# Sums over partitions for the modulation: one fp32 product against a split accumulator in single-pass products

**Trace summary.** The page is one execution under the profiler, slowest core; times in us unless marked ns, Lnnn a source line. Parts: engine busy times, 40 slices in busy tenths (PEclk is TensorE's granted clock), DMA queues, the critical chain, the costliest instruction groups (busy, mean ns, idle before and its releaser), DMA issues.

```text
span 3492.9 us, 41870 instructions
## 1 busy us (share of the span) xinstructions
PE 3424.5 (98%) x15760; PEld 2822.4 (81%) x15760; DVE 2244.0 (64%) x2053; ACT 1395.4 (40%) x1077; POOL 478.5 (14%) x293
## 2 busy tenths in 40 slices
PE   8999999999999999999998999999999999999997
PEld 7888888878887888788777888888888888888886
DVE  7664546788877887764575493445666655555555
ACT  6343433343333333433544334444333333333332
POOL 0000005200000000100000287663000000000000
PEclk9999999999999999999999999999999999999999
DMA  7555557788888887644444456777666565555552
GB/s 266 194 185 185 189 191 253 295 315 314 323 298 305 313 315 288 233 181 143 160 182 170 172 216 219 235 234 270 222 223 230 197 223 203 203 196 201 204 199 89
DMA packets 148932, 789.14 MB, mean 226 GB/s; under 512 B 14316, under 2 KB 47356, under 8 KB 61656
## 3 DMA queue, kind: packets, MB, share of 16 engines
q1 hardware_dynamic: 85680, 610.47, 48.2%
q0 software_dynamic: 25840, 145.80, 11.4%
q10 hardware_dynamic: 37312, 31.46, 2.8%
HBM read 751.96 MB, written 35.71 MB: 226 GB/s over the span
## 4 chain that ended last, share of the span: by engine, by line
PE 89%; DVE 5%; ACT 3%; issue 3%; DMA 1%; DVEq 0%; ACTq 0%; SPq 0%; POOLq 0%
PE ps L1744 27%; PE ps L1746 27%; PE ps L1745 27%; PE ps L1772 2%; ACT hi L530 2%; PE ps L2235 2%; DVE adaacc L1259 1%; DMA adaraw<-in_w_ada 1%; DVE lo L993 1%; PE ps L1938 1%; DVE y L1674 0%; PE ps L1874 0%; PE ps L1851 0%; PE ps L2060 0%; DVE hTl L1001 0%
## 5 line engine op out<-in xcount | busy, mean ns | idle before, releaser
L530 ACT CAST hi<-raw 128x2048 fp32r<-128x2048 f32 x576 | 1100.0, 1910 | 1861.5 <-PE ps L1746 1847.7
L993 DVE TENSOR_TENSOR lo<-raw,hi 128x2048 fp32r<-128x2048 f32 x500 | 1145.1, 2291 | 876.0 <-ACT hi L530 862.8
L1744 PE MATMUL ps<-hi,hTh 128*128 128x512 f32 x3008 | 1189.7, 396 | 4.5 <-DVE hTl L1001 4.5
L1746 PE MATMUL ps<-hi,hTl 128*128 128x512 f32 x3008 | 1173.5, 390 | 0.0
L1745 PE MATMUL ps<-lo,hTh 128*128 128x512 f32 x3008 | 1172.6, 390 | 0.0
L1744 PEld LDWEIGHTS ps<-hi,hTh 128*128 128x128 f32 x3008 | 566.2, 188 | 127.3 <-issue 8.6
L1746 PEld LDWEIGHTS ps<-hi,hTl 128*128 128x128 f32 x3008 | 565.5, 188 | 119.1
L1745 PEld LDWEIGHTS ps<-lo,hTh 128*128 128x128 f32 x3008 | 566.2, 188 | 113.2
L1744 PE MATMUL ps<-hi,pactTh 128*128 128x512 f32 x1024 | 403.0, 394 | 7.5 <-DVE pactTl L1667 4.6
L1746 PE MATMUL ps<-hi,pactTl 128*128 128x512 f32 x1024 | 399.8, 390 | 0.0
L1745 PE MATMUL ps<-lo,pactTh 128*128 128x512 f32 x1024 | 399.5, 390 | 0.0
(11 more groups left out here) (347 smaller groups left out, 2279.7 us busy)
## 6 DMA issues: line engine op xcount, KB each, us to landing
raw<-in_w_peer SPq DMA_DIRECT2D x256, 1024.0 KB, 4.8
raw<-in_w_ffn SPq DMA_DIRECT2D x132, 1024.0 KB, 6.3
adaraw<-in_w_ada POOLq DMA_DIRECT2D x96, 1024.0 KB, 6.8
raw<-in_w_first SPq DMA_DIRECT2D x88, 1024.0 KB, 4.8
raw<-in_w_second SPq DMA_DIRECT2D x72, 1024.0 KB, 4.8
raw<-in_w_merge SPq DMA_DIRECT2D x28, 1024.0 KB, 5.6
w_scratch<-wst ACTq DMA_DIRECT2D x32, 512.0 KB, 3.3
wc<-w_scratch POOLq DMA_DIRECT2D x32, 512.0 KB, 4.7
```

The costliest lines, as they stand in the source:

```text
L530: nc.scalar.copy(hi[:, s, :], raw[:, s, :]).then_inc(hi_done, 1)
L993: V.tensor_tensor(lo[:, s, :], raw[:, s, :], hi[:, s, :].bitcast(F32), ALU.subtract).then_inc(lo_done, 1)
L1744: T.matmul(out, th[stat], hi[:, s, cut], start=start, stop=False)
L1746: return T.matmul(out, tl[stat], hi[:, s, cut], start=False, stop=stop)
```

**Timings so far.**

| what | value |
|---|---|
| median of 3 runs | 3498.85 us (3495.52 to 3499.11) |
| profiled execution, its own time | 3494.47 us |
| its span in the profile | 3492.9 us, granted TensorE clock 0.994 |
| TensorE (PE) busy | 3424.5 us, 98% |
| DVE / ACT / POOL busy | 2244.0 (64%) / 1395.4 (40%) / 478.5 us (14%) |
| sums over partitions (L1938) | 48 records of 128x512, 592 ns mean, 22.5 us |
| rounding of a piece on ACT (L530), 128x2048 | 1910 ns mean |
| rest of a piece on DVE (L993), 128x2048 | 2291 ns mean |
| modulation step on DVE (L1259), 128x1024 | 1281 ns mean, 180 times |
| cast to factTh on ACT (L729), 128x1024 | 1.02 us (the one at 776.40 us) |

**Computes.**

```python
# second_block; c is (1, 2048), w_ada is (2048, 12288), b_ada is (12288,)
sc = jax.nn.silu(c)
mod = sc @ w_ada[l] + b_ada[l]
sh1, sc1, ga1, sh2, sc2, ga2 = jnp.split(mod, N_ADA, axis=-1)
h = _rmsnorm(x, g_mix[l]) * (1.0 + sc1[:, None, :]) + sh1[:, None, :]

# first_block, the stage that runs meanwhile; D_FF is 5632
hf = rms_norm(x, g_ffn[layer]) @ w_ffn_in[layer]
x = x + (jax.nn.silu(hf[..., :D_FF]) * hf[..., D_FF:]) @ w_ffn_out[layer]
```

**Patch.**

`ada_sum` multiplied a fp32 column of ones by the fp32 accumulator, one matmul for each half of 512 columns. Now ACT copies the accumulator, rounded, to `adah` (fp32r), DVE subtracts that from the accumulator into `adal` (fp32r, in the accumulator's place), and TensorE multiplies both by a rounded column of ones, accumulating in PSUM. In the loop both new operations come in the down pieces (ACT after piece 8, DVE after piece 9) for the sum in the next group. For the first two splits they come ahead of the loop, and the first sum is made one piece later. The loop of ACT is unrolled by two.

```diff
@@ tiles and semaphores @@
+    "ada_hi": "ACT: splits' leading parts", "ada_lo": "DVE: and rests", "onesr_in": "DVE: column of ones",
...
+    adah = at("adah", [P, 1024], F32R, A + 16 * K)
+    adal = at("adal", [P, 2, 1024], F32R, A + 24 * K)
...
+    onesr = small("onesr", [P, 1], F32R)
@@ ACT @@
             nc.scalar.activation(rstd[:, 0, :], ssum[:], ACT.Sqrt).then_inc(sem("root_done"), 1)
             ffn_fold_hi(3)
 
+            def ada_hi(a, u):
+                act.wait_ge(sem("ada_sum"), 16 * a + 16)
+                if not isinstance(a, int) or a >= 1:
+                    act.wait_ge(sem("ada_mm"), a)
+                nc.scalar.copy(adah[:], adaacc[:, u]).then_inc(sem("ada_hi"), 1)
+
             def silu(g):
                 first = isinstance(g, int) and g == 0
                 act.wait_ge(piece_used, 4 * Q_FFN + 4 if first else 12 * g + 4 * Q_FFN)
@@ @@
             for j in range(8):
                 q, s = divmod(4 * Q_FFN + j, 4)
                 round_piece(q + 1, s)
+                if j == 0:
+                    ada_hi(0, 0)
                 if j == 3:
                     silu(0)
+            ada_hi(1, 1)
 
             def ffn_hi(b, to):
                 act.wait_ge(sem("ffn_tr"), b + 1)
                 nc.scalar.copy(to[:], quarters(4)).then_inc(sem("ffn_hi"), 1)
 
-            def ffn_group(b):
+            def ffn_group(b, u):
                 for j in range(12):
                     gate_up_down(b, j)
+                    if j == 8:
+                        ada_hi(b + 2, u)
                     if j == 1:
                         ffn_hi(b, factTh)
                     if j == 3:
@@ @@
                     if isinstance(b, int) and b == FF_GROUPS - 2 and j == 10:
                         ffn_hi(b + 1, lastTh)
 
-            with act.Fori(0, FF_GROUPS - 3) as b:
-                ffn_group(b)
-            ffn_group(FF_GROUPS - 3)
-            ffn_group(FF_GROUPS - 2)
+            with act.Fori(0, (FF_GROUPS - 3) // 2) as m:
+                for u in range(2):
+                    ffn_group(2 * m + u, u)
+            for u in range(2):
+                ffn_group(FF_GROUPS - 3 + u, u)
             for j in range(5):
                 if j >= 1:
                     act.wait_ge(sem("x_sum"), 4 * (FF_GROUPS - 1) + j + 2)
@@ @@
                 between(3)
 
             step(V.memset(ones[:], 1.0))
+            V.tensor_copy(onesr[:], ones[:, 0:1]).then_inc(sem("onesr_in"), 1)
             dve.wait_ge(sem("cols_in"), 16)
             for g in range(4):
                 f = FOLD_MEM + g
@@ @@
                 dve.wait_ge(sem("ada_sum"), 16 * a + (2 * j + 2))
                 dve.sem_inc(sem("ada_used"), 1)
 
+            def ada_lo(a, u):
+                dve.wait_ge(sem("ada_hi"), a + 1)
+                V.tensor_tensor(adal[:, u], adaacc[:, u], adah[:].bitcast(F32), ALU.subtract).then_inc(sem("ada_lo"), 1)
+
             def ada_row(a, b):
 
                 dve.wait_ge(sem("ada_mm"), a + 1)
@@ @@
             for j in range(8):
                 q, s = divmod(4 * Q_FFN + j, 4)
                 rest_piece(q + 1, s)
-                if j == 1:
+                if j == 0:
+                    ada_lo(0, 0)
+                if j == 2:
                     ada_row(0, 6)
                 ada_piece(1, j, 1, False)
             ffn_mul(0)
+            ada_lo(1, 1)
             def ffn_group(b, u):
                 for j in range(12):
                     if j >= 8:
@@ @@
                         ada_row(b + 1, 4)
                     if j < 8:
                         ada_piece(b + 2, j, u, False)
+                    if j == 9:
+                        ada_lo(b + 2, u)
                     if isinstance(b, int) and b == FF_GROUPS - 2 and j == 10:
                         ffn_lo(b + 1, lastTl, lastTh)
 
@@ @@
                     merged_turn(j - 1)
 
             def ada_sum(a, b, u):
-                pe.wait_ge(sem("ada_sum"), 16 * a + 16)
+                pe.wait_ge(sem("ada_lo"), a + 1)
+                if isinstance(a, int) and a == 0:
+                    pe.wait_ge(sem("onesr_in"), 1)
                 for k in range(2):
-                    ins = T.matmul(ps[0:1, b + k, :], ones[:, 0:1], adaacc[:, u, 512 * k:512 * k + 512],
-                                   start=True, stop=True)
+                    half = slice(512 * k, 512 * k + 512)
+                    T.matmul(ps[0:1, b + k, :], onesr[:], adah[:, half], start=True, stop=False)
+                    ins = T.matmul(ps[0:1, b + k, :], onesr[:], adal[:, u, half], start=False, stop=True)
                 ins.then_inc(sem("ada_mm"), 1)
 
             def ffn_in_turn(g):
@@ @@
                 wide_piece(Q_FFN, s, 0)
                 if s == 0:
                     ffn_in_turn(3)
-                if s == 1:
+                if s == 2:
                     pe.wait_ge(sem("fold_t"), FOLD_FFN + 3)
                     ada_sum(0, 6, 0)
             pe.wait_ge(sem("wo_out"), 4)
```

**Outcome.** About level: a run takes 0.24% less time than it did.

| | kernel before | changed kernel |
|---|---|---|
| median | 3499.38 us (3495.52 to 3503.18, 11 runs) | 3491.05 us (3486.64 to 3494.7, 11 runs) |
| ratio | 1 | 0.9976, 95% interval 0.9967 to 0.9984 |
| span of the profiled execution | 3492.9 us | 3489.6 us |

The change makes the kernel 8.3 us faster. The two profiled executions differ by only 3.3 us: that of before (3494.47 us) was one of its fastest, and that of the changed kernel was already 3.1 us late when the FFN began, ahead of the change.

What follows compares the result with a forecast made beforehand. TensorE was taken to set the pace in the first block's FFN. Eleven sums at 1.1 us give 12.3 us, less 2.4 us at the entry: 9.9 us off 3498.85, so 3489.0 us, range 3484.0 to 3495.5.

Steps and rivals of the forecast that it cites:

- The size of a sum: Sums over partitions on TensorE: about 2.0 us each, four single-pass products 0.9 us, so 1.1 us saved a sum.
- The steady groups: In the loop's down pieces: ACT's copy (about 1.0 us) and DVE's subtraction (1.22 us) fit, with no wait.
- The entry into the loop: From 728 us to the loop: two subtractions and ACT's second part put factTl at 784.8 us, 2.4 us later.
- Where TensorE waits: At the entry: TensorE waits for factTl, 2.4 us later, and the first sum's 1.1 us gain is lost there.

Runs made afterwards that it cites:

- the entry undone: Changed kernel without its part ahead of the loop, first two splits summed by fp32 products as before: 3485.78 us, ratio 0.9959 to the kernel before.

**Why the prediction was right, and which term was off.**

**The outcome.** The changed kernel takes 3491.05 us against 3499.38 us, 0.9976 of it (0.9967 to 0.9984). The forecast was 3489.0 us, and faster. The main cause of the gain is TensorE's time for the sums over partitions, on an engine that is busy 98% of the span: with the single-pass products alone, without the copy and the subtraction, the kernel was 12.3 us faster than before (ratio 0.9965, interval 0.9953 to 0.9977). The copy and the subtraction, with the old products, made it 3.2 us slower (ratio 1.0009, interval 1.0000 to 1.0019). The two together make 9.1 us; the changed kernel gained 8.3 us in one comparison and 10.2 us in another.

**The size of a sum: right.** The prediction read 2.0 us for a sum from starts of matmuls (2.47 us between two that enclose it, less two plain intervals of 0.23), took 0.9 us for four single-pass products, and so 1.1 us saved (its 12.3 us for eleven sums are eleven times the unrounded 1.12). The trace after has 1.38 us between the same two matmuls, 1.09 us less, and groups of the loop follow each other in 67.1 to 67.2 us instead of 68.2. The records' own durations (592 ns each before, 396 after) would not have told it, since they overlap. The Trainium skill, "FP8 and Floating Point Precision", TensorE Precision Notes, says that true FP32 takes four passes through the array; the trace agrees nearly, with about 1.0 us for a product of 512 columns against 0.23 us for a plain one.

**The steady groups: right.** The prediction expected no wait from the new work in the loop, because it stands beside the down pieces, where DVE has no modulation work. With the new work alone the distance from the third sum to the eleventh was 547.7 us, before 547.6 us.

**The entry into the loop: right in kind, half its size.** There TensorE's second sum waits for `factTl`, the rest of the turned FFN activations, which DVE makes. The prediction put `factTl` 2.4 us later, since two subtractions and ACT's second copy now come ahead of it, and named this as the only loss. It came 4.9 us later in both traces of the changed kernel, and the second sum with it (59.7 us behind the norm's statistics instead of 54.8). Two subtractions take 2.4 us of it; DVE's waits for modulation pieces from DMA grew from 1.4 us to 3.2 us in both traces, and its waits for ACT's rounding from 0.6 us to 1.4 and 1.6 us, while other short waits shrank by 0.2 and 0.4 us. With the copy and the subtraction alone the waits for the rounding were 1.4 us too, and in the kernels without them at the entry 0.6 us. What the prediction left out is that these waits could grow: DVE is the pace of that stretch (59.4 of 67 us busy before), and the next modulation piece is loaded only when DVE has used an earlier one, so lateness of DVE may come back as longer waits for loads. That the waits for loads grew is measured; that the new work is what lengthened them is not shown, for they were 2.3 us with the copy and the subtraction alone and also 2.3 us with the products alone.

**Where TensorE waits: at another place, with the same loss.** The prediction had the whole wait at `factTl`; that was wrong. TensorE already waits 4.63 us ahead of it, for the first FFN product (`fact`), and then only 0.4 us for `factTl`. The prediction overlooked `fact`: before, it was ready only 0.3 us ahead of its turn on TensorE, so that DVE could not be later without a wait. The prediction also lacked what follows: behind that wait the granted clock was 0.50 (1.2 GHz), and matmuls started 0.43 us apart instead of 0.23 until about 5 us after. Eight transposes and nine matmuls took 5.43 us (781.15 to 786.58); the same at a turn in the loop before, at the full clock, took 2.93 us (844.39 to 847.32). That is 2.5 us more. The Trainium skill, "TensorE: Matmul & The Clock Gate", Wait — 56ns, not 53.3ns?, gives 426.7 ns from start to start for 512 columns on the cold clock; the 0.43 us here agree.

These 2.5 us did not make the second sum later. TensorE's work from the turn to that sum took 6.5 us before (774.38 to 780.90), so at the full clock it would have been done at about 787.7 us (an estimate from these rows), and `factTl` ended at 790.43. With the copy and the subtraction alone, on the old products, the clock did not fall behind `fact`; TensorE waited 2.48 us for `fact` and then 2.87 us for `factTl`. DVE took 9.4 us from the end of `fact` to the end of `factTl` in both kernels, and the second sum began 0.1 us after `factTl` in both. So `factTl` set the loss there, as the prediction had it; the wait for `fact` and the low clock only took the place of waiting for `factTl`.

**What the entry cost in all.** Counted from the end of the norm's statistics, the third sum began 4.7 and 5.9 us later than before in the two traces, though two sums had already become 1.1 us shorter; the prediction amounts to 1.3 us. The difference between the two traces is a wait of TensorE in the first turn of the loop, for DVE to add the result of the down pieces to `x`: 0.6 and 1.7 us, and none before. The products alone had it too (1.2 us), and with the entry undone it was gone; what brings it on stays open. With the copies and subtractions of the first two splits left out again, and their sums in fp32, the kernel took 3485.78 us, 4.1 us less than the changed kernel on the same chip (3489.84 us), and the wait for `fact` was 0.17 us. The ranges of the two overlap (the slowest of the one took 3488.33 us, the fastest of the other 3486.86 us), so the 4 us are a size and not a figure; the waits in the traces carry the cause.

**Why the time still fell in the range.** The entry was 3.4 to 4.6 us worse than forecast, and yet the gain, 8.3 and 10.2 us in two comparisons, is close to the 9.9 us forecast. Part of it came back in the loop: from the third sum to the eleventh the trace of before has 547.6 us, 1.8 us more than eight undisturbed groups of 68.22 us, 1.0 us of it waits for drains of down pieces; the traces of the changed kernel have 537.3 and 537.9 us, 0.1 and 0.7 us more than eight of 67.15 us. Such waits came to other amounts in other kernels, so whether the shorter sums removed them or chance did stays open. From the norm's statistics to the end, the two traces of the changed kernel are 6.4 and 6.5 us shorter than that of before, which is one of the fastest of its kernel (3494.47 us, with medians of 3499.38 and 3501.09 us); where its other executions lose the rest, no trace shows. The executions of either kernel lie up to 8 us apart. That the gain came within 2 us of the forecast, with the entry 3 to 5 us worse than it, is therefore in part luck.

**What to carry to other kernels.**

When a bottleneck engine works through products of several passes, read what one costs from the starts of the instructions around it; a split into single passes pays if the engines that make the parts have gaps in every group, and here the products alone returned 12.3 us of 3500. Look apart at the stretch where the helper engine is itself the pace: two sums out of twelve stood there, they save 2.2 us, and leaving them alone made the kernel about 4 us faster than changing them. When several waits follow each other there, look which one ends last before adding up: here a wait of 4.6 us and a lower clock behind it (2.5 us) came ahead of a result that was late anyway by 4.9 us, and the 4.9 us were the loss. Behind the last wait of such a stretch a lower clock does add to the time: in the kernel with the new work and the old products it was 1.65 us there.

**What the runs showed that was not expected.**

- After 4.63 us of idling TensorE worked at a granted clock of 0.50 in both traces of the changed kernel. After waits of 2.12 and 2.48 us for the same product, in the kernels with one half of the change, the granted clock showed no drop, and the turn took 1.06 us instead of 1.94.
- A wait of 2.87 us in the kernel with the new work alone was followed by a drop (the sum's four records took 3.43 us instead of 1.88); waits of 1.30 to 1.67 us at the same place were not. From the start of that fp32 sum to the second matmul behind it were 3.80 us (790.20 to 794.00), at full clock 2.15 us (850.81 to 852.96): 1.65 us more, and these stood in no wait's place, as the next sum followed 3.0 us later than in the loop, 1.1 us of it a wait for a drain.
- Rounding the accumulator costs ACT 1.05 us and the subtraction DVE 1.22 us for 128x1024, close to the cast (1.02 us) and the subtraction (1.22 us) of that shape before.
